# Six raw weight buffers in the projection, and 1 KB of scratch for dynamic DMAs

**Profile.** The page is one execution under the profiler, slowest core; times in us unless marked ns, Lnnn a source line. Parts: engine busy times, 40 slices in busy tenths (PEclk is TensorE's granted clock), DMA queues, the critical chain, the costliest instruction groups (busy, mean ns, idle before and its releaser), DMA issues.

```text
span 686.7 us, 10894 instructions; the slowest of 8 cores (679.2 to 686.7 us)
## 1 busy us (share of the span) xinstructions
PE 661.6 (96%) x4230; PEld 579.1 (84%) x4230; DVE 462.5 (67%) x822; ACT 318.6 (46%) x519; POOL 97.5 (14%) x73
## 2 busy tenths in 40 slices
PE   4899999999999999999999999999999999999995
PEld 4799999989899898788888876768799989999994
DVE  4589988659585785576777587859766555555554
ACT  5565544345443463553344243432475444444443
POOL 1234323313233105230000011000000000000001
PEclk9989999999999999899999999999999999999999
DMA  7783433322332309455445041102537556656521
GB/s 197 202 254 118 131 98 104 117 82 79 97 108 72 134 24 200 106 125 125 94 94 124 1 154 62 62 1 93 183 131 239 199 189 192 188 183 185 184 93 61
DMA packets 71091, 87.25 MB, mean 127 GB/s; under 512 B 37368, under 2 KB 55608, under 8 KB 70392
## 3 DMA queue, kind: packets, MB, share of 16 engines
q1 hardware_dynamic: 71041, 86.57, 43.2%
HBM read 72.79 MB, written 13.80 MB: 126 GB/s over the span
## 4 chain that ended last, share of the span: by engine, by line
PE 91%; DMA 3%; DVE 3%; ACT 2%; issue 0%; SPq 0%; DVEq 0%; ACTq 0%
PE psum L236 33%; PE psum L1978 29%; PE psum L1638 5%; PE psum L1652 5%; PE psum L1363 5%; PE psum L1331 2%; PE psum L1333 2%; PE psum L1286 2%; PE psum L1278 2%; PE psum L1287 2%; DMA p_raw_rest<-w_kv 1%; PE psum L739 1%; DMA k_work_raw<-x_own_t 1%; PE psum L734 1%; DVE f_part_max L1207 1%; DMA p_raw_rest<-w_q 1%
## 5 line engine op out<-in xcount | busy, mean ns | idle before, releaser
L236 PE MATMUL psum<-k_work_hi,p_wk_hi 128*128 128x256 f32 (+1 forms) x384 | 111.5, 290 | 3.3 <-DVE p_wk_lo L520 3.3
L236 PE MATMUL psum<-k_work_lo,p_wk_hi 128*128 128x256 f32 (+1 forms) x384 | 108.5, 282 | 0.0
L236 PE MATMUL psum<-k_work_hi,p_wk_lo 128*128 128x256 f32 (+1 forms) x384 | 108.5, 282 | 0.0
L1862 DVE TENSOR_TENSOR c_w_lo<-k_w_raw,c_w_hi 128x1024 fp32r<-128x1024 f32 x48 | 58.5, 1222 | 31.3 <-ACT c_w_hi L1777 31.0
L236 PEld LDWEIGHTS psum<-k_work_hi,p_wk_hi 128*128 128x128 f32 (+1 forms) x384 | 70.2, 183 | 4.5 <-DVE p_wk_lo L520 3.7
L236 PEld LDWEIGHTS psum<-k_work_lo,p_wk_hi 128*128 128x128 f32 (+1 forms) x384 | 70.2, 183 | 0.7
L236 PEld LDWEIGHTS psum<-k_work_hi,p_wk_lo 128*128 128x128 f32 (+1 forms) x384 | 70.2, 183 | 0.0
L236 PE MATMUL psum<-k_value_hi,k_work_hi 128*128 128x512 f32 x128 | 51.4, 402 | 0.0
L236 PE MATMUL psum<-k_value_hi,k_work_lo 128*128 128x512 f32 x128 | 50.8, 397 | 0.0
L1777 ACT ACTIVATE c_w_hi<-k_w_raw 128x1024 fp32r<-128x1024 f32 x48 | 49.1, 1047 | 1.9 <-DVE k_work_raw L1571 1.1
L1978 PE MATMUL psum<-k_work_hi,c_w_hi 128*128 128x256 f32 x176 | 49.2, 280 | 0.5 <-DVE k_work_lo L1867 0.5
(11 more groups left out here) (266 smaller groups left out, 1828.0 us busy)
## 6 DMA issues: line engine op xcount, KB each, us to landing
k_w_raw<-w_ff SPq DMA_DIRECT2D x64, 512.0 KB, 4.3
k_work_raw<-x_t SPq DMA_DIRECT2D x32, 256.0 KB, 3.3
feat<-k_latt SPq DMA_DIRECT2D x32, 256.0 KB, 2.5
v_dram<-p_raw_rest SPq DMA_DIRECT2D x16, 256.0 KB, 3.0
k_w_raw<-w_o SPq DMA_DIRECT2D x8, 512.0 KB, 5.2
p_raw_rest<-w_kv SPq DMA_DIRECT2D x5, 612.0 KB, 6.7
p_wk_hi<-feat SPq DMA_DIRECT2D x4, 512.0 KB
p_wk_lo<-feat SPq DMA_DIRECT2D x4, 512.0 KB, 6.3
```

The lines of the kernel that those rows point to most:

```text
L236: op = nc.tensor.matmul(out, w[i], a[j], start=start and k == 0, stop=stop and k == 2, skip_group_check=shared)
L1862: nc.vector.tensor_tensor(w_lo[i % RING], raw[:, i % RAW, :], w_hi[i % RING].bitcast(F32), ALU.subtract).then_inc(w_ready, 1)
```

**Starting point.**

| | us |
|---|---|
| median of 3 runs | 688.27 (687.23 to 689.39) |
| profiled execution, span of the slowest core (core 0) | 686.7 |
| spans of the eight cores | 679.2 to 686.7 |
| its mean granted clock; that of the cores with 679.2 and 680.4 us | 0.988; 0.997 |
| TensorE busy, core 0 | 661.6 (96%) |
| VectorE busy | 462.5 (67%) |
| ScalarE busy | 318.6 (46%) |
| mean DMA rate | 127 GB/s |

**Task.**

```python
def _hybrid_mixer(h, pos, w_in, b_f, g_q, w_q_up, g_kv, w_kv_up, w_o):
    p = jnp.einsum('bsd,dc->bsc', h, w_in)
    fq, fk, fv, f_logit, q_lat, kv_lat, k_rope_raw = jnp.split(p, IN_SPLITS, axis=-1)
    ...                                   # forgetting attention, 8 heads x 64
    ...                                   # latent attention, 8 heads
    return jnp.einsum('bsc,cd->bsd', o, w_o)

def reference(x, g_mix, w_in, ...):       # x (1, 2048, 1024) float32, one layer
    h = _rmsnorm(x, g_mix[l])
    x = x + _hybrid_mixer(h, pos, w_in[l], ...)
    h2 = _rmsnorm(x, g_mlp[l])
    u = jnp.einsum('bsd,df->bsf', h2, w_ff1[l])
    x = x + jnp.einsum('bsf,fd->bsd', jnp.square(jax.nn.relu(u)), w_ff2[l])
    return _rmsnorm(x, g_final)
```

**Patch.** The ring of raw buffers for weight chunks has six entries in place of three, one in `latt` and now five in `raw_rest` (P x 5 x 1224 float32 in place of P x 2 x 1224), each with a semaphore. The scratch set aside for dynamic DMAs is given as 1,024 bytes in place of the default.

```diff
 def project(nc, memory, signals, block, io, keep, feat, v_dram, aug, fixed):
     QTR = 4
-    RAW = 3
+    RAW = 6
     XC = KC // QTR
...
-    nc = bacc.Bacc("TRN2", target_bir_lowering=False, num_devices=1)
+    nc = bacc.Bacc("TRN2", target_bir_lowering=False, num_devices=1, dynamic_dma_scratch_size=1024)
```

**Estimate beforehand.** TensorE was taken to bound the start of the kernel, except at one wait for key and value weights. Sum: 688.3 - 6.3 + 0.6 = 682.6 us, 8 times in 10 between 680.3 and 686.8 us.

**Outcome.** The edit hardly moved the run time (-0.48%).

| | before | after |
|---|---|---|
| median of 5 runs, us | 688.27 (687.23 to 689.42) | 685.11 (683.80 to 757.41) |
| ratio, 95% interval | | 0.9952 (0.9931 to 0.9973) |
| span of the slowest core in the profile, us | 686.7 (core 0) | 683.2 (core 5) |
| spans of the eight cores, us | 679.2 to 686.7 | 679.1 to 683.2 |

The kernel became faster by 3.2 us by the medians, by 0.48% by the ratio.

What follows compares the result with a forecast made beforehand.

Steps and rivals of the forecast that it cites:

- The load goes behind an unbroken queue, lands at 23 to 25 us, and is split by 28.5 us: First key and value weight load, with six buffers: lands at 23 to 25 us instead of 29.2, split before TensorE needs it.
- The first pieces could suffer: Way to no gain: deeper queue shares bandwidth with first pieces, TensorE starts 3 us later, 688.5 us; within 0.3% given 0.10.
- The loads keep up narrowly, VectorE must move forward, 0.6 us for both: Later key and value chunks: loads 3.0 us against TensorE's 2.8 us each; 0.6 us off for a late chunk or busy VectorE.
- At most 6.3 us can be had: Gap after the query phase: 3.3 us wait for key and value weights plus about 3 us of work lost to clock.
- the two terms: TensorE's 3.3 us wait after the query phase, and about 3 us of work lost to reduced clock behind it.
- The term of the clock: Granted clock of 0.50 from 32 to 36 us and 0.73 from 36 to 40 us loses about 3 us of work.

**Why the prediction was right, and what it mis-sized.**

The forecast was 682.6 us with a range of 680.3 to 686.8 and a chance of 0.86 for faster by over 0.3%; 685.11 us is inside the range and faster by 3.2 us, of 5.7 forecast.

**The main cause of the gain.** TensorE no longer waits in the projection for the low halves of the key and value weights: in the profiles it waited 1.1 to 3.3 us on the eight cores before, 2.2 on average, and not at all after. With these waits went the half clock behind them, 0.6 us on the mean core. The mean core's span, over the executions timed, fell by 2.8 us. The smaller scratch took no part: alone it gave 688.12 us, ratio 1.0003. On it the Trainium skill's "SBUF — State Buffer", section "SBUF size: 192, 224, or 256?", says that 16 KiB per partition are kept for the descriptor ring of DMAs whose descriptors software makes. Here all rows of DMA issues have SyncE, and the run with 1 KB alone agrees that nothing needed the room.

**The load goes behind an unbroken queue, lands at 23 to 25 us, and is split by 28.5 us.** Right: it was issued at 14.00 us instead of 19.48, ScalarE could start on it at 24.37 us, and the split was there at 27.5 us. The bytes ahead of it mattered more than its own issue. When only the query chunks were loaded six ahead and the key and value chunks three ahead as before, it was issued at 19.05 us and took 4.19 us, where it had taken 9.74 us; the kernel took 685.77 us, roughly two thirds of the gain by the ratios, whose intervals overlap. But the key and value chunks then came late further on (3.5 us of waits on the slowest core), so the deeper ring is needed for them as well if the wait is to go.

**The first pieces could suffer.** TensorE's start did not: the first matmul is at 8.6 to 9.9 us on the eight cores, before at 8.5 to 10.1. The loads did share the bandwidth: the median load of a key and value chunk took 11.1 us from issue to landing on the slowest core instead of 6.7. But these chunks were issued 5.5 to 14 us earlier, and the mean rate over the first 30 us rose from 209 to 262 GB/s on the slowest core (on the eight cores from 209 to 226 before to 262 to 275 after).

**The loads keep up narrowly, VectorE must move forward, 0.6 us for both.** Neither cost anything; TensorE ran without a stop from 9.85 us to beyond 85 us, also from 60 to 70 us, where VectorE was busy 9.72 of 10 us.

**At most 6.3 us can be had: the step that failed, as the sum took it whole.** It added the wait of 3.3 us and 3 us of half clock behind it, both read from core 0, the slowest of one execution. Both were there, and core 0's own span fell by 5.8 us, from 686.7 to 680.9. But the time is the slowest of eight cores, and core 0 was last by bad luck: in 39 other executions of the kernel before it was last in 4. In the profile seven cores waited less and six lost no clock in the front. When the front was cured, another core set the end, core 5 with 683.2 us. The mean core is the better guide: it waited 2.2 us instead of 3.3 and lost 0.6 us of clock instead of 3. Two more profiles of kernels with three buffers and nothing filled in the front gave 2.5 and 3.0 us of wait and 0.6 and 0.9 us of clock, so the two terms together were 2.9 to 3.9 us, not 6.3. The term of the clock was mis-sized most. Filling the wait in the kernel before with needless matmuls kept every core at full clock there and gave 687.51 us, ratio 0.9987 (0.9968 to 1.0006), and not 3 us less; but these matmuls and the waits left after them held TensorE for 3.1 us on the mean core, so the run gives no price of the clock alone.

**What set the end in its place.** At the start of the attention TensorE idles for 1.0 us, and six of eight cores then lose 3.4 or 5.1 us by a granted clock of 0.50, before and after the change. Core 0 had lost 3.4 us there, core 5 loses 5.1 us. From the slowest core before to the slowest after, 3.3 + 3.4 us won in the front, less 1.7 us more in the attention, less a start that is 0.8 us later on core 5, makes 4.2 us; the spans differ by 3.5, and 0.7 us stay unexplained. Eight matmuls in the idle 1.0 us took the loss away on all eight cores, and the changed kernel fell to 681.99 us. The same matmuls in the kernel before gave 686.03 us. So the buffers are worth 4.0 us with this loss out of the way, and 3.2 us with it; with intervals of 1 to 2 us that difference is not shown. Of the 4.0 us about 3 are the wait, the mean over the cores in the profile of that run (2.2 to 4.1 us). The last 1 us may be the clock lost in the front on four of its cores, 1.7 us each. Filling the front there as well took this loss away and gave 686.08 us, the same time, so what that clock costs stays open.

The Trainium skill's "TensorE: Matmul & The Clock Gate", section "What's actually happening", has only two levels of this gate, half and full. The slices here agree: those within a loss show 0.50, the others 1.00, and one in between holds an edge.

**What to carry to other kernels.**

When the metric is the slowest of several cores, read the wait that a change removes on every core, not on the one that came last; its excess over the mean is luck that another core may have next time. When a load comes late, look at the queue ahead of it: with the holes in it filled, this load landed 4.9 us earlier although each load took longer. And once a wait is gone, look for the next short idle time of TensorE that some cores pay for with half clock; if it can't be taken away, a few matmuls in it can be worth nearly as much as the buffers were (3.1 us by the medians, 685.11 to 681.99).

**What the runs showed of the hardware.**

An idle time of 1.0 us was followed by a loss of clock on six of eight cores, and by none on the others, with the same instructions (3.4 or 5.1 us in the profiled executions before and after; 1.7 us also occurred). After the change the two cores that kept their clock there lost 1.7 us behind the second idle place at 487 to 490 us, and the six others lost nothing there.

How long TensorE waited in the front didn't tell whether a core lost clock: with three buffers a core with waits of 4.5 us in all lost none, and one with 1.8 us lost 1.7 us.

Eight matmuls of 128x128 by 128x256, 1.2 us, in the idle 1.0 us were enough to keep full clock through the start of the attention on all eight cores. With eight cores loading at once, 340 GB/s were reached on one core over 4 us.
